# Where the value pages of a paged attention are placed: beside the prompt's heads or beside the output projection

**Trace summary.** How to read it: one execution, slowest core, us unless ns; L and a number is a source line. 1 busy time by engine, 2 the same in 40 slices (tenths; PEclk the granted TensorE clock), 3 DMA queues, 4 the chain that set the end, 5 groups by cost and what they waited for, 6 DMA issues and landing times.

```text
span 2839.4 us, 50530 instructions
## 1 busy us (share of the span) xinstructions
PE 2651.8 (93%) x19656; PEld 2325.7 (82%) x19656; DVE 1426.1 (50%) x5629; ACT 732.9 (26%) x981; POOL 156.6 (6%) x317
## 2 busy tenths in 40 slices
PE   5899999977768699989999999999999999999998
PEld 3799989952333255659999999999999999999998
DVE  4787776765778732234434343434343434343433
ACT  4332212212333521133222222222222222222221
POOL 0100000012101122200000000000000000000000
PEclk7999999988867699989999999999999999999999
DMA  7689999998999887753222222222223222222221
GB/s 242 239 285 328 332 344 341 338 363 283 376 358 355 289 294 262 271 186 130 91 90 90 90 90 90 90 90 90 93 101 100 95 90 90 90 90 90 90 90 64
DMA packets 274531, 532.93 MB, mean 188 GB/s; under 512 B 16410, under 2 KB 177787, under 8 KB 272980
## 3 DMA queue, kind: packets, MB, share of 16 engines
q1 hardware_dynamic: 214573, 361.52, 37.1%
q0 software_dynamic: 39472, 142.46, 13.7%
q10 hardware_dynamic: 20247, 25.73, 2.5%
HBM read 503.94 MB, written 24.05 MB: 186 GB/s over the span
## 4 chain that ended last, share of the span: by engine, by line
PE 79%; DMA 7%; DVE 7%; issue 2%; ACT 2%; SPq 1%; ACTq 0%; POOL 0%; POOLq 0%; DVEq 0%
PE ps L711 78%; DVE t_work L1802 4%; DMA t_r<-in_cache_k 4%; DMA t_r<-in_cache_v 2%; DMA t_wraw<-in_w_in 1%; PE ps L714 1%; DVE t_xl L1639 0%; DVE t_stg L1695 0%; DVE t_nmax L1940 0%; SPq L584 0%; DVE t_wl L1639 0%; DVE t_work L1639 0%; DVE t_auxL L1947 0%; SPq L570 0%; ACT L1425 0%
## 5 line engine op out<-in xcount | busy, mean ns | idle before, releaser
L711 PE MATMUL ps<-t_xh,t_wh 128*128 128x260 f32 (+1 forms) x4352 | 949.1, 293 | 11.9 <-DVE t_xl L1639 11.8
L711 PE MATMUL ps<-t_xh,t_wl 128*128 128x260 f32 (+1 forms) x4352 | 935.7, 291 | 0.0
L711 PE MATMUL ps<-t_xl,t_wh 128*128 128x260 f32 (+1 forms) x4352 | 934.1, 290 | 0.0
L1639 DVE TENSOR_TENSOR t_wl<-t_wraw,t_wh 128x1024 fp32r<-128x1024 f32 x376 | 459.9, 1224 | 870.2 <-ACT t_wh L1236 870.2
L1236 ACT ACTIVATE t_wh<-t_wraw 128x1024 fp32r<-128x1024 f32 x376 | 398.1, 1060 | 1644.0 <-PE ps L711 1643.8
L711 PEld LDWEIGHTS ps<-t_xh,t_wh 128*128 128x128 f32 x4352 | 685.5, 190 | 94.2 <-issue 63.8
L711 PEld LDWEIGHTS ps<-t_xh,t_wl 128*128 128x128 f32 x4352 | 685.8, 189 | 11.8
L711 PEld LDWEIGHTS ps<-t_xl,t_wh 128*128 128x128 f32 x4352 | 685.4, 189 | 9.1
L1802 DVE CUSTOM_DVE_ANT_0 t_work<-t_r,t_work 128x128 f32<-128x128 f32 x2048 | 454.5, 285 | 154.9 <-DMA t_r<-in_cache_k 142.7
L711 PE MATMUL ps<-t_hh,t_wh 128*128 128x260 f32 x1408 | 285.8, 284 | 3.4 <-issue 3.4
L711 PE MATMUL ps<-t_hh,t_wl 128*128 128x260 f32 x1408 | 284.7, 284 | 0.0
(11 more groups left out here) (256 smaller groups left out, 1197.0 us busy)
## 6 DMA issues: line engine op xcount, KB each, us to landing
t_r<-in_cache_k SPq DMA_DIRECT2D x256, 512.0 KB, 7.2
t_r<-in_cache_v POOLq DMA_DIRECT2D x256, 512.0 KB, 6.5
t_wraw<-in_w_up SPq DMA_DIRECT2D x44, 2048.0 KB, 8.0
t_wraw<-in_w_in SPq DMA_DIRECT2D x22, 2048.0 KB, 11.6
t_wraw<-in_w_down SPq DMA_DIRECT2D x22, 2048.0 KB, 7.8
t_wraw<-in_w_o SPq DMA_DIRECT2D x11, 2048.0 KB, 12.2
scr_proj<-t_stg ACTq DMA_DIRECT2D x40, 256.0 KB, 5.5
t_aux<-scr_proj ACTq DMA_DIRECT2D x8, 768.0 KB, 18.4
```

The costliest lines, as they stand in the source:

```text
L711: return pe.matmul(out, lhsT, rhs, start=start, stop=stop)
L1639: return dve.tensor_tensor(out, in0, in1, op)
```

**Old kernel.**

| what | before |
|---|---|
| time, median of 3 runs | 2842.98 us (2842.8 to 2843.91) |
| profiled execution | 2841.29 us, span 2839.4 us |
| mean granted TensorE clock | 0.95 |
| TensorE busy | 2651.8 us (93%) |
| VectorE busy | 1426.1 us (50%) |
| ScalarE busy | 732.9 us (26%) |
| DMA, whole span | 532.93 MB, mean 188 GB/s |
| key pages | 256 loads of 512 KB by SyncE's queue, median 7.2 us to landing |
| value pages | 256 loads of 512 KB by GpSimd's queue, median 6.5 us to landing |
| chain of waits, by engine | PE 79%, DMA 7%, DVE 7%, issue 2%, ACT 2% |

**Task.**

```python
xn = rms_norm(x, norm1_g)
proj = xn @ w_in                              # pool, conv, q, k, v and forget columns
y_pool = causal_pool_mix(...); y_conv = h_b * causal_dwconv(h_c * h_x, ...)
q, k = rms_norm(q), rms_norm(k)               # per head
# prompt:  causal attention, 512 x 512 for each of 8 heads, with a forget bias
# samples: keys and values of 32 pages per sequence, found through page_table
k_past = cache_k[l, page_table].reshape(db, past, N_HEADS, HEAD_DIM)
v_past = cache_v[l, page_table].reshape(db, past, N_HEADS, HEAD_DIM)
o = softmax(q k^T * scale + c_q - c_k) @ v
x = x + concat(norm(y_pool), norm(y_conv), norm(y_att)) @ w_o
x = x + (silu(conv(a) + b) * gate) @ w_down   # a, gate = rms_norm(x) @ w_up
```

**Change tried.** In `page_slots`, `rate` is the number of value pages of a step. Beside the heads it was two pages in two of three steps and is two pages in every second step. From the output projection on it was four pages in two of three steps and two in the third, and is four in every step; before step 142 (`TAIL`) the steps outside the heads keep the rule of before. The buffers, the order of the pages, their products and the key pages are as they were.

```diff
         while done < PAGES:
-            rate = ((2 if at % 2 == 0 else 0) if at < CHUNKS else (2 if at % 3 else 0) if HEAD0 < at < k_end[-1] else
-                    (4 if at % 3 else 2))
+            rate = ((2 if at % 2 == 0 else 0) if at < CHUNKS else (2 if at % 2 else 0) if HEAD0 < at < k_end[-1] else
+                    2 if at % 3 == 0 and at < TAIL else 4)
             take = min(rate, PAGES - done)
             if take:
                 values[at] = [r * PAGES + done + i for i in range(take)]
```

**Estimate beforehand.** The prediction took the head stage as close to bound by its loads and the output projection as bound by TensorE. Minus 17, plus 10, plus 4 gave minus 3 us: 2840 us, between 2829 and 2853.

**After the run.** Run time went up by 0.61%.

The changed kernel takes 2857.64 us (median of 6 runs, 2854.73 to 2860.41) against 2841.03 us before (6 runs, the three given above among them). The ratio is 1.0061, 95% interval [1.0048, 1.0074]: slower by 0.6%, 17 us, outside the range of the prediction and on its other side.

A forecast was written before the change was run, and what follows sets the result against it.

The forecast's parts named there:

- The head stage is close to bound by its loads: Head stage: at 700 to 900 us DMA engines busy 1.00 and 0.96 of the time, TensorE and VectorE have gaps.
- 17 us come back: Head stage: of 26 us freed by moving 18 pages out, an estimated 17 us is gained.
- 9.4 MB into 26 us: Head stage: the 18 moved pages of 512 KB, 9.4 MB, take 26 us of loading at 363 GB/s.
- A pair takes 1.1 us beside the weight products, nine pairs 10 us: Output projection, bound by TensorE: nine more pairs of value pages at about 1.1 us each add 10 us.
- 4 us for pages that land late, mostly at the stage's start: Output projection: four pages every step over four buffers add 4 us, mostly at its start, where the residual is loaded.
- 325 GB/s against the 363: Output projection: loads rise from 285 to roughly 325 GB/s, under what the head stage moves, so little lateness was added.
- The way to the other side, 2855 us: Heads give back only 6 us; output projection waits 8 us beside 10 of products: 2855 us; slower had chance 0.26.
- VectorE's 12.7 us of waits for key pages in 180: Head stage, 800 to 980 us: VectorE waits only 12.7 us for key pages, so not all 26 us come back.

**Why the prediction was wrong.**

The main cause of the measured outcome, stated outright: moving 18 value pages from the heads to the output projection gave back nothing measurable beside the heads (3 us at most), while in the output projection, where TensorE was busy for 221.7 of the 230 us from 1010 to 1240 us, the denser page loads made pages land late (11 us) and nine more pairs of products ran (6 us). Together that is the 17 us by which the kernel became slower. That the output projection costs this is shown by runs that took out one part each. Why the heads gave nothing back is shown only in part.

- **"The head stage is close to bound by its loads", 17 us come back: wrong, and this is the step that failed.** The prediction took a DMA share of 0.96 to 1.00 at 354 to 372 GB/s as the stage's floor or nearly so, and turned 9.4 MB into 26 us, of which it counted 17. With the nine pairs left out of the output projection, so that only the changed spacing beside the heads was left, the kernel took 2838.86 us, ratio 1.0002 [0.9988, 1.0015]. VectorE's multiplication of the key pages has a part in the pace: with half of that work left out, and not one load fewer, before's kernel took 2825.25 us, 15 us less. It is not the whole: VectorE's waits for key pages then rose from 32.8 to 75.3 us, so the loads are close behind; and with half of that work left out of both kernels the changed one still lost 16.7 us. The sign was in the waits: VectorE was busy for 196.0 of the 248 us from 714 to 962 us and waited 32.8 us for key pages, and with fewer loads TensorE's wait for value pages (21.7 us) turned into a wait for the probabilities (18.3 us before, 50.0 us after). Two more things came with the new spacing, and no run separates them: the steps in which TensorE waits for the probabilities no longer hold a pair of value pages, and the granted clock of the stage was 0.71 in place of 0.75, with 10 us more in the heads' own products.
- **A pair takes 1.1 us beside the weight products, nine pairs 10 us: right in kind, somewhat high.** Adding the products alone cost 6 us by the ratios and 8.4 us in the traces.
- **4 us for pages that land late, mostly at the stage's start: the place wrong and the size under half.** Made without their loads, on data already on the chip, the nine pairs' products left the kernel 11 us faster than the changed one. That is 0.38 points of the ratio to before, and packing before's pages into four a step, without moving any page between stages, cost the same 0.38 points (interval 0.19 to 0.58). The prediction compared average rates, 325 GB/s against the 363 that the head stage moves. The loss comes in bursts: every four chunks, beside a 2 MB weight load, a pair is split, which costs about 2.8 us, of which 1.1 us do not show as a wait at all. With six of these weight loads cut to an eighth the changed kernel took 2843.03 us, 14 us less.
- **The way to the other side, 2855 us** (the heads are paced by their own chain and VectorE's key work and give back only 6 us, TensorE waits 8 us for late pages beside 10 us of products) named the kind of thing that happened. That it ends only 2.6 us from the measured 2857.64 us is partly luck: measured were about 0, 11 and 6 us, so its terms were off by 6, 3 and 4 us. Evidence for it, VectorE's 12.7 us of waits for key pages in 180, was in the prediction already; slower got a chance of 0.26.

**What to carry to other kernels.**

Before work is moved out of a stage, ask which engine the stage's in-order chain stands on, and read a DMA share near 1.00 beside the busy time and the waits of that engine: the share alone does not show that fewer loads shorten the stage. Ask also what stands in the steps in which an engine waits anyway: in the traces here a pair of value pages fitted inside such a wait, though no run tests what that is worth. Moving work into a stage where one engine has hardly any idle time costs most of its work there, whatever the other stage has spare. And judge a ring of buffers by the burst, not by the average: leave slack in the steps in which a large load runs on another queue, for instance by keeping the lighter step there.

**What the runs showed of the hardware.**

- A DMA share of 0.97 did not fix the stage's time: it stood beside 360 GB/s and beside 367 GB/s, with a stage 7.5 us shorter in the second.
- With fewer value pages beside the heads the granted clock there was 0.70 to 0.71 in place of 0.75, and one of the heads' own products (8x512) took 1090 ns in place of 852.
- In the output projection each pair of pages that was split by a wait every four chunks stood 10 to 11 us behind the issue of a 2 MB load on the other queue.
- Two value pages on four column strips take 1.04 us together and one page alone takes 1.03 us. A page that comes late thus costs its wait and about 1 us more, which the list of waits does not show.
